# A 24-slot weight ring that also holds tables and norm vectors, whole matrices as loads, and a later scatter, in an encoder with a mixture of experts

## The edit

The ring has 24 slots. The mixer's constants, its gating masks, the scaled queries and keys and the norm vectors, which had buffers of their own, are put in slots. Layer 0 starts its ring at slot 0, layer 1 at slot 4; slots 0 to 3 hold, between the layers, the pooling windows with the scale, the pooling weights and two norms' vectors. The weights of a matrix are laid out so that a partition holds 8 neighbouring rows, and a load is a whole matrix of four units, except the first six matrices of layer 0 (two units a load), the two after those and the last one of layer 1 (one unit a load). TensorE reads the columns of gate, up and of the gathered tokens in groups of four with a step of eight. The scatter of an expert stands behind the first gate unit of the next expert; that of the last expert of a layer stays at the end. The vectors of norms 1 and 2 are loaded as one row, spread over the partitions by a matmul with a row of ones, and copied by ScalarE from PSUM to SBUF; the pooling scale is spread in the same way, and VectorE multiplies the pooling weights by it from PSUM before the pooling matmuls reuse those banks. Five small copies per routing of the gate values are gone.

```diff
-RING, UNIT = 20, 2048
-PAIR = 2
+RING, UNIT = 24, 2048
...
-EXPERT_UNITS = 12
+MATRIX_UNITS = 4
+EXPERT_UNITS = 3 * MATRIX_UNITS
...
-MIX_SLOT = (0, 1, 4, 5, 8, 10, 14, 16) + (0, 1, 4, 5) + (8, 10, 14, 16)
-SLOT_EARLY, SLOT_QK, SLOT_GLA, SLOT_BIAS, SLOT_PROB, SLOT_SOFT = 2, 6, 7, 9, 12, 13
-HIGH_SLOT, LOW_SLOT = (17, 11, 15), 18
-
-
-POOL_SLOT = tuple((TURN_UNITS + i) % RING for i in range(2))
-POOL_UNITS = len(POOL_SLOT)
-FIRST_SLOT = (0, (TURN_UNITS + POOL_UNITS) % RING)
+MIX_SLOT = (4, 5, 6, 7, 12, 13, 18, 20) + (4, 5, 6, 7) + (12, 13, 18, 20)
+SLOT_SCALED, SLOT_EARLY, SLOT_QK, SLOT_GLA, SLOT_BIAS, SLOT_UNUSED, SLOT_PROB, SLOT_SOFT = 0, 2, 8, 9, 10, 11, 14, 15
+HIGH_SLOT, LOW_SLOT = (22, 16, 17), 21
+SLOT_TABLES, SLOT_NORM0 = 19, 23
+
+
+
+POOL_UNITS = 2
+SLOT_WINDOWS, SLOT_W_POOL, SLOT_NORM1, SLOT_NORM2 = 0, 1, 2, 3
+BETWEEN_LOADS = (2, 1, 2, 2)
+SLOT_NORM3 = 4
+NORM_SLOT = (SLOT_NORM0, SLOT_NORM1, SLOT_NORM2, SLOT_NORM3)
+FIRST_SLOT = (0, MATRIX_UNITS)

...
+def pieces_of(layer):
+
+    for matrix in range(TURN_UNITS // MATRIX_UNITS):
+        units = MATRIX_UNITS
+        if layer == 0 and matrix < RING // MATRIX_UNITS:
+            units = 2
+        elif layer == 0 and matrix < RING // MATRIX_UNITS + 2 or layer == 1 and matrix == TURN_UNITS // MATRIX_UNITS - 1:
+            units = 1
+        for first in range(0, MATRIX_UNITS, units):
+            yield MATRIX_UNITS * matrix + first, units
+
+
+PIECES = [dict(pieces_of(layer)) for layer in range(2)]
...
         x_sb = sb("x_sb", [P, NT, D])
-        ln_par = sb("ln_par", [P, 2, 2, D])
+        norm_par = [ring[:, slot, :].rearrange("p (b n) -> p b n", b=2) for slot in NORM_SLOT]
...
-        gla_tmp = ln_par[:, :, :, :].rearrange("p a b n -> p (a b n)")
+        gla_tmp = ring[:, SLOT_SCALED:SLOT_SCALED + 2, :].rearrange("p s n -> p (s n)")
...
-            weights = [[A[w][layer].rearrange("e (u p k) n -> (e u) p k n", k=2 * PAIR, p=P)
-                        for w in ("w_gate", "w_up", "w_down")] for layer in range(DEPTH)]
+            weights = [[A[w][layer].rearrange("e (p k) n -> e p k n", p=P) for w in ("w_gate", "w_up", "w_down")]
+                       for layer in range(DEPTH)]
...
-                for j in range(0, TURN_UNITS, PAIR):
-                    e, part = divmod(j, EXPERT_UNITS)
-                    m, q = divmod(part, 4)
+                for j, units in PIECES[layer].items():
+                    matrix, q = divmod(j, MATRIX_UNITS)
+                    e, m = divmod(matrix, 3)
                     slot = moe_slot(layer, j)
                     if j >= RING:
-                        sp.wait_ge(unit_used, turn * TURN_UNITS + moe_used(layer, j + 1 - RING))
+                        sp.wait_ge(unit_used, turn * TURN_UNITS + moe_used(layer, j + units - 1 - RING))
                     elif first:
-                        first(slot)
+                        first(slot, units)
                     else:
-                        sp.wait_ge(unit_used, last_turn * TURN_UNITS + moe_used(layer, last_of_slot(layer, slot + 1)))
-                    src = weights[layer][m][(4 * e + q) // PAIR]
-                    dst = ring[:, slot:slot + 2, :].rearrange("p s (k n) -> p (s k) n", k=2)
-                    if alone(layer, j + 1):
-                        for i in range(PAIR):
-                            rows = slice(2 * i, 2 * i + 2)
-                            sp.dma_start(dst[:, rows, :], src[:, rows, :]).then_inc(landed[slot + i], 16)
-                    else:
-                        sp.dma_start(dst, src).then_inc(landed[slot], 16)
+                        sp.wait_ge(unit_used, last_turn * TURN_UNITS + moe_used(layer, last_of_slot(layer, slot + units - 1)))
+                    sp.dma_start(ring[:, slot:slot + units, :].rearrange("p s (k n) -> p (s k) n", k=2),
+                                 weights[layer][m][e][:, 2 * q:2 * (q + units), :]).then_inc(landed[slot], 16)
...
+                elif slot == SLOT_TABLES:
+                    sp.wait_ge(oT_psum, 4)
+                elif slot == SLOT_NORM0:
+                    sp.wait_ge(x_ready, NT)
...
-                elif slot != RING - 1:
+                elif slot != SLOT_UNUSED:
                     sp.wait_ge(gla_o_psum, NT)
...
-            def after_layer_0(slot):
-                if slot in POOL_SLOT:
-                    sp.wait_ge(unit_used, turns0 * TURN_UNITS + (MIX_UNITS + POOL_SLOT.index(slot) + 1))
+            def after_layer_0(slot, units):
+                if slot < MATRIX_UNITS:
+                    sp.wait_ge(x_ready, 3 * NT)
                 else:
-                    sp.wait_ge(unit_used, more0 * TURN_UNITS + moe_used(0, last_of_slot(0, slot)))
-
-            pool_units = ((pool_m, A["pool_windows"].rearrange("(s p) g t -> p s g t", p=P)),
-                          (ring[:, POOL_SLOT[1], :].rearrange("p (g k n) -> p g k n", g=4, k=2),
-                           A["w_pool"][0].rearrange("g (k p) n -> p g k n", p=P)))
-            for slot, (dst, src) in zip(POOL_SLOT, pool_units):
-                sp.wait_ge(unit_used, more0 * TURN_UNITS + moe_used(0, last_of_slot(0, slot)))
-                sp.dma_start(dst, src).then_inc(landed[slot], 16)
-            load_turn(1, turns0, None, lambda slot: after_layer_0(slot + 1))
+                    sp.wait_ge(unit_used, more0 * TURN_UNITS + moe_used(0, last_of_slot(0, slot + units - 1)))
+
+            sp.wait_ge(unit_used, more0 * TURN_UNITS + moe_used(0, last_of_slot(0, MATRIX_UNITS - 1)))
+            sp.dma_start(pool_m, A["pool_windows"].rearrange("(s p) g t -> p s g t", p=P)).then_inc(landed[SLOT_WINDOWS], 16)
+            sp.dma_start(scale_rows, A["pool_scale"][0].rearrange("(r n) -> r n", r=2)).then_inc(landed[SLOT_WINDOWS], 16)
+            sp.dma_start(w_pool, A["w_pool"][0].rearrange("g (k p) n -> p g k n", p=P)).then_inc(landed[SLOT_W_POOL], 16)
+            for i in (1, 2):
+                layer, which = divmod(i, 2)
+                for n, a in enumerate(("ln_g", "ln_b")):
+                    sp.dma_start(norm_par[i][0:1, n, :], A[a][layer, which:which + 1, :]).then_inc(landed[NORM_SLOT[i]], 16)
+            load_turn(1, turns0, None, after_layer_0)
             more1 = more_rounds_of(sp, 1)
             with sp.Fori(0, ROUNDS - 1) as r:
                 with sp.If(more1 > r):
                     load_turn(1, turns0 + r + 1, turns0 + r)
+            sp.wait_ge(unit_used, (turns0 + more1) * TURN_UNITS + moe_used(1, last_of_slot(1, SLOT_NORM3)))
+            for n, a in enumerate(("ln_g", "ln_b")):
+                sp.dma_start(norm_par[3][:, n, :], A[a][1, 1].partition_broadcast(P)).then_inc(norm3_in, 16)
             for t in range(NT):
...
-            def load_ln(i):
-                layer, which = divmod(i, 2)
-                for n, a in enumerate(("ln_g", "ln_b")):
-                    pool.dma_start(ln_par[:, i % 2, n, :], A[a][layer, which].partition_broadcast(P)).then_inc(ln_in[i], 16)
-
             pool.wait_ge(gla_o_psum, NT)
-            load_ln(0)
-            load_ln(1)
-            pool.wait_ge(oT_psum, 4)
-            pool.dma_start(pool_scale_sb, A["pool_scale"][0].partition_broadcast(P)).then_inc(pool_in, 16)
-            for i in (2, 3):
-                pool.wait_ge(x_ready, NT * (i - 1))
-                load_ln(i)
+            for n, a in enumerate(("ln_g", "ln_b")):
+                pool.dma_start(norm_par[0][:, n, :], A[a][0, 0].partition_broadcast(P)).then_inc(norm0_in, 16)
...
+            def fours(src, h):
+
+                return src.rearrange("p (n h k) -> p h n k", h=2, k=4)[:, h, :, :]
+
             def gather(m):
                 pe.wait_ge(pick_ready, m + 1)
                 for t in range(NT):
                     for h in range(2):
                         last = mm(bank[7][SLOTS * h:SLOTS * (h + 1), :], pick[:, t, :],
-                                  x_sb[:, t, HALF * h:HALF * (h + 1)], start=t == 0, stop=t == NT - 1)
+                                  fours(x_sb[:, t, :], h), start=t == 0, stop=t == NT - 1)
                 last.then_inc(gather_psum, 1)

...
-            def stream(dst, lhs, layer, unit0, turns0, layer_turn):
+            def stream(dst, lhs, layer, unit0, turns0, layer_turn, between=None, columns=True):

                 for q in range(4):
                     slot = moe_slot(layer, unit0 + q)
-                    if q % PAIR == 0:
-                        pe.wait_ge(landed[slot], moe_landed(layer, unit0 + q, turns0, layer_turn))
-                    elif alone(layer, unit0 + q):
+                    if unit0 + q in PIECES[layer]:
                         pe.wait_ge(landed[slot], moe_landed(layer, unit0 + q, turns0, layer_turn))
                     for kk in range(2):
                         k = 2 * q + kk
+                        weight = ring[:, slot, D * kk:D * (kk + 1)]
                         for h in range(2):
                             last = mm(dst[SLOTS * h:SLOTS * (h + 1), :], lhs[:, k % 4, SLOTS * (k // 4):SLOTS * (k // 4 + 1)],
```

(140 more changed lines are left out.)

## What the kernel has to compute

```python
def reference(x, ...):
    for layer in range(DEPTH):                      # DEPTH = 2
        if layer % 2 == 0:
            h = x @ w_in[i]
            o_gla = gla_mixer(...)                  # both directions, chunks of 64
            o_diff = diff_mixer(...)                # two softmax maps per head
            mix = concatenate([o_gla, o_diff]) @ w_out_mix[i]
        else:
            mix = pool_mixer(x, w_pool[j], pool_scale[j])
        x = layer_norm(ALPHA * x + mix, ln_g[layer, 0], ln_b[layer, 0])
        ffn = grouped_moe(x, w_router, router_bias, w_gate[layer], w_up[layer], w_down[layer])
        x = layer_norm(ALPHA * x + ffn, ln_g[layer, 1], ln_b[layer, 1])
    return x

def pool_mixer(x, w_pool, scale):
    pooled = window_sum / count - xg                # four groups, windows 2, 4, 8, 16
    y = einsum('bsgc,gcd->bsgd', pooled, w_pool)
    return y * scale

def grouped_moe(x, w_router, router_bias, w_gate, w_up, w_down):
    gates = ...                                     # best group, top 2 experts in it
    for e in range(16):
        h = silu(xt @ w_gate[e]) * (xt @ w_up[e])
        y = y + gates[:, e:e + 1] * (h @ w_down[e])
```

## Baseline

| What | Value |
|---|---|
| median of three runs | 1119.06 us (1118.76 to 1120.14) |
| the profiled execution's own time | 1119.85 us |
| its span | 1118.0 us |
| PE busy | 1025.6 us (92% of the span) |
| DVE busy / ACT busy | 259.1 us (23%) / 149.3 us (13%) |
| DMA moved | 432.18 MB, mean 387 GB/s |
| DMA from 250 to 350 us | 428 GB/s, PE busy 96.33 of 100 us |
| issue to landing of a 2 MB gate load, median | 26.4 us |
| TensorE clock, mean over the span | 0.964 of full |

### Its profile

How to read it: one execution, slowest core, us unless ns; L and a number is a source line. 1 busy time by engine, 2 the same in 40 slices (tenths; PEclk the granted TensorE clock), 3 DMA queues, 4 the chain that set the end, 5 groups by cost and what they waited for, 6 DMA issues and landing times.

```text
span 1118.0 us, 12362 instructions
## 1 busy us (share of the span) xinstructions
PE 1025.6 (92%) x5102; PEld 447.9 (40%) x5102; DVE 259.1 (23%) x566; ACT 149.3 (13%) x271; POOL 10.3 (1%) x24
## 2 busy tenths in 40 slices
PE   6999868999999999999999569999999999999995
PEld 5998653333333333333333433333333333333331
DVE  4666752111111111111111641111111111111114
ACT  6535520000000000000001121000000000000001
POOL 1000000000000000000000000000000000000000
PEclk9999887999999999999999859999999999999998
DMA  9735693999999999999999989999999999999993
GB/s 360 290 114 226 237 410 151 430 428 428 426 427 429 427 427 429 426 428 427 427 428 417 427 340 375 429 428 426 427 427 428 428 428 426 429 428 426 428 429 142
DMA packets 35049, 432.18 MB, mean 387 GB/s; under 512 B 3911, under 2 KB 5207, under 8 KB 8236
## 3 DMA queue, kind: packets, MB, share of 16 engines
q1 hardware_dynamic: 33276, 425.39, 90.4%
q0 software_dynamic: 1712, 5.92, 1.3%
HBM read 430.24 MB, written 1.06 MB: 386 GB/s over the span
## 4 chain that ended last, share of the span: by engine, by line
PE 82%; DMA 8%; DVE 7%; issue 1%; ACT 1%; DVEq 0%; SPq 0%
PE bank L862 55%; DMA ring<-w_up_dram 8%; PE bank L565 5%; PE bank L841 5%; PE bank L894 5%; PE bank L583 3%; PE bank L584 2%; PE bank L585 2%; DVE xT L1521 2%; DVE small L1401 1%; DVE x_sb L1407 1%; DVE x_sb L1415 1%; PE bank L952 1%; DMA ring<-x_T_dram 0%; PE bank L723 0%
## 5 line engine op out<-in xcount | busy, mean ns | idle before, releaser
L862 PE MATMUL bank<-ring,arena 128*64 128x512 f32 x2048 | 453.7, 600 | 5.7 <-DMA ring<-w_up_dram 3.7
L862 PEld LDWEIGHTS bank<-ring,arena 128*64 128x64 f32 x2048 | 145.5, 138 | 309.2 <-issue 303.0
L862 PE MATMUL bank<-ring,xT 128*64 128x512 f32 x1024 | 226.8, 595 | 0.0
L1515 DVE TENSOR_TENSOR xT<-xT,bank 128x512 f32<-128x512 f32 x32 | 22.0, 689 | 490.3 <-PE bank L862 490.3
L862 PEld LDWEIGHTS bank<-ring,xT 128*64 128x64 f32 x1024 | 70.6, 137 | 133.3 <-issue 128.6
L894 PE MATMUL bank<-xT,arena 64*128 64x512 f32 x256 | 63.6, 615 | 28.7 <-DVE xT L1521 28.7
L1164 ACT ACTIVATE xT<-bank 128x512 f32<-128x512 f32 x32 | 19.1, 597 | 494.0 <-PE bank L862 494.0
L981 ACT ACTIVATE arena<-bank 128x512 f32<-128x512 f32 (+3 forms) x71 | 34.0, 479 | 317.6 <-PE bank L841 274.8
L1521 DVE COPY xT<-bank 128x512 f32<-128x512 f32 x32 | 22.1, 692 | 213.0 <-PE bank L862 213.0
L841 PE MATMUL bank<-x_sb,arena 128*64 128x512 f32 x272 | 67.7, 620 | 0.0
L894 PEld LDWEIGHTS bank<-xT,arena 64*128 64x128 f32 x256 | 22.1, 186 | 72.0 <-DVE xT L1521 56.9
(11 more groups left out here) (191 smaller groups left out, 599.9 us busy)
## 6 DMA issues: line engine op xcount, KB each, us to landing
ring<-w_gate_dram SPq DMA_DIRECT2D x64, 2048.0 KB, 26.4
ring<-w_up_dram SPq DMA_DIRECT2D x64, 2048.0 KB, 25.8
ring<-w_down_dram SPq DMA_DIRECT2D x63, 2048.0 KB, 24.3
ring<-w_in_units_dram SPq DMA_DIRECT2D x12, 1024.0 KB, 13.9
ring<-w_out_units_dram SPq DMA_DIRECT2D x4, 1024.0 KB, 4.7
ln_par<-ln_g_dram POOLq DMA_DIRECT2D x4, 512.0 KB, 7.7
ln_par<-ln_b_dram POOLq DMA_DIRECT2D x4, 512.0 KB, 8.7
ring<-w_down_dram SPq DMA_DIRECT2D x2, 1024.0 KB, 41.2
```

The costliest lines, as they stand in the source:

```text
L862: last = mm(dst[SLOTS * h:SLOTS * (h + 1), :], lhs[:, k % 4, SLOTS * (k // 4):SLOTS * (k // 4 + 1)], ring[:, slot, D * kk + HALF * h:D * k ...
L1515: v.tensor_tensor(hidden, silu_g, bank[5][:, :], ALU.mult).then_inc(h_ready, 1)
```

## On the chip

Run time went up by 0.82%.

| | before | after |
|---|---|---|
| median, runs measured together | 1118.91 us (4 runs) | 1126.62 us (1126.34 to 1127.65, 4 runs) |
| span of the profiled execution | 1118.0 us | 1125.7 us |
| PE busy | 1025.6 us | 1043.8 us |
| DMA moved, packets | 432.18 MB, 35049 | 429.56 MB, 22531 |
| DMA rate from 350 to 450 us | 427 GB/s | 431 GB/s |

The kernel became slower: the ratio is 1.0082, with a 95% interval of 1.0064 to 1.0101. The prediction, 1117 us with a range of 1110 to 1123, was wrong, also in direction.

A forecast was written before the change was run, and what follows sets the result against it. The prediction took the DMA queue to set the end of the expert stages, and summed layer 0 -5.4, between the layers +6 and layer 1 -2.4 to -1.8 us from 1119.06: about 1117 us, 8 times in 10 between 1110 and 1123.

The forecast's parts named there:

- the stretch between the layers: From layer 0's last scatter to layer 1's first expert matmul: claimed to become slower by +6 us in all.
- the first norm's wait for its spread rows and their copies: Between the layers: the first norm waits for four spread rows and their copies, about +3.5 us.
- the scaling of the pooling weights ahead of the pooling: Between the layers: the scaling now stands ahead of the pooling, 2.3 us by a like operation.
- the queue sets the end: Expert stages: the DMA queue, 29.4 us an expert, is slower than TensorE, 27.17 us, so what counts is its end.
- the later scatter gives nothing: Experts: it hides 28.7 us of waits, 0.9 us an expert, leaving TensorE about 26.3 us; credited with nothing.
- the two bounds, the queue's and TensorE's: Per expert: 29.4 us for the DMA to load 12 units at 428 GB/s, against 27.17 us on TensorE.
- Four more slots: Ahead of each expert stage: four more slots fill while the queue idles, 9.8 us less to load.
- The two stages together: Expert stages of both layers: -5.4 us in layer 0 and -2.4 us in layer 1.
- The cost at the end of a stage: End of each layer's experts: the whole up matrix lands late, 7.04 us of matmuls follow instead of 3.65, +3.4 us.
- strided reads of the weights: TensorE in the experts: strided weight reads may cost up to 3 us an expert; given nothing, as the queue sets the end.

## Afterwards

### Why the prediction was wrong

**The step that failed is the stretch between the layers.** The prediction gave it +6 us: 3.5 for the first norm's wait for its spread rows and their copies, the rest for the scaling of the pooling weights ahead of the pooling. It measured +23.2 us (49.6 to 72.8 us, last scatter to first expert matmul), which is more than the 14.6 us that both expert stages gained, and so the kernel is slower. The main cause is the norm vectors that are spread over the partitions by matmuls and copied by ScalarE: with these vectors copied by the DMA instead, and all else of the change kept, the stretch is 54.0 us and the kernel takes 1108.14 us in place of 1126.62.

**Why the first norm's rows cost 14.8 us and not 3.5.** The chain of the changed kernel has it in two rows: 6.75 us in which TensorE starts nothing, and then 7.20 us of four matmuls, back to back, with the last copy and its hand-over 0.8 us behind them. The prediction's 3.5 us has no room for a TensorE that starts late, nor for one at half clock. What the clock cost is an estimate: eight records of another float32 matmul with 512 columns, the gather's, took 3.66 us at a granted clock of 0.50 and 1.72 us at 1.00. By that ratio the four matmuls would take 3.4 us at full clock, and the 14.8 us are 6.75 for the late start, 3.8 for the clock, and some 4.2 for what the prediction had priced at 3.5.

- TensorE started nothing for several us after the expert loop. From the end of its last scatter to its next matmul it took 6.75 us in the changed kernel, 7.38 with the norm vectors copied by the DMA, 6.73 with the scatter back at the end of its expert, and 6.48 with two units a load. What it was to work on was there: the load behind the rows in the queue had landed at 610.7 us in the changed kernel, where TensorE started at 614.95; and with the vectors copied by the DMA it needed only loads that were there at 600.1 us, and started at 613.86. The kernel before has the same loop, but TensorE had 9.0 us there to wait for VectorE's norm, which would hide such a gap. Each of the four gaps has one fetch of instructions in the DMA's records, whose engine they do not name. The Trainium skill, "Runtime: NRT & Kernel Launch", section "Instruction fetch mechanics", says that a taken branch to a page outside the window of a sequencer must wait for a DMA fetch of it. The trace agrees as far as it goes; what share of the gap is the fetch and what share the skipped rounds was not isolated.
- The clock fell in that gap. By stretch of the changed kernel, with PEclk third from the end:

```profile
595.00:608.00 13.00, 12.09 (x58) 4.46 (x54) 2.73 (x4) 2.26 (x3) 0.00 (x0) 1.00 1.05 427
608.00:615.00 7.00, 0.25 (x3) 0.05 (x1) 0.00 (x0) 0.00 (x0) 0.00 (x0) 0.83 0.98 419
615.00:623.00 8.00, 8.00 (x10) 3.16 (x11) 0.08 (x1) 2.60 (x5) 0.00 (x0) 0.50 1.04 444
```

  Full clock (2.4 GHz) before the gap, half (1.2 GHz) for all of the spreading. The Trainium skill, "TensorE: Matmul & The Clock Gate", "Part 1: The HAM clock gate", names the same two levels and an idle array as what brings the lower; the rows agree. In the kernel before the clock fell in the same place (0.65 of full over 618 to 628 us), but no extra matmuls stood on the path there.

**The pooling came 8.7 us later after the norm, not 2.5.** The second norm's rows are copied by ScalarE only after both deviations of the first norm, then come the two matmuls that spread the pooling scale (3.78 us at half clock) and only then the scaling of the pooling weights (2.36 us). With the norm vectors copied by the DMA this is +4.8 us, the price of the scale alone: two matmuls at half clock that start only when TensorE is out of its loop, and the scaling from PSUM ahead of the pooling.

**That the queue sets the end, so that the later scatter gives nothing, was wrong too.** With the scatter back at the end of its expert the kernel took 1137.76 us, 11.1 us more. In the traces 9.3 of 10.3 us lie in the expert stages; up to 3.6 us of it all may be chance of the clock. The prediction compared the two bounds, the queue's and TensorE's, before the ring grew. Then they lay close: TensorE waited 2.0 us for loads in layer 0 and 1.8 us in layer 1. Four more slots take 9.8 us off the queue's bound by the prediction's own count, and TensorE's old step of 27.17 us an expert is then the higher bound: with it TensorE waited for no load in either layer, and the stages were only 3.0 and 2.3 us shorter than before the change. It is the shorter step, 26.20 us, that let the larger ring show.

**The rest held in part.** The queue set the ends of both expert stages, earlier than before, and whole matrices took part of the gain back, 7.2 us by the run with two units a load (1119.45 us). The two stages together gained 14.6 us where 7.8 was forecast. The scatter is most of what the forecast lacked; the steady rate adds about 2 us in each layer (430 GB/s in place of 428 over 250 to 500 us, by an estimate over 400 us), and 2.9 us are layer 0's first matmuls at a higher clock. The cost at the end of a stage was put on the wrong load: the prediction had TensorE wait for the last up matrix, and the chain waits for the last gate (until 577.25 and 1082.80 us). It allowed strided reads of the weights up to 3 us an expert on TensorE; they cost nothing that shows, with 599 and 600 ns a record.

### What to carry to other kernels

Before work is given to an engine because it is idle in a stretch, look at what the idle time hid: here it hid 6.5 to 7.4 us after a loop and a fall of the clock, and four matmuls became a 14.8 us wait on the path. The DMA's copies of the norm vectors, 2 MB in all, cost nothing that shows (layer 1's experts took 435.0 us with them and 435.1 without), where the rows spread on chip cost 18.5 us. When two bounds lie within a few us of each other, a change that lowers one of them is priced against the other as it then stands, and not against itself.

### What the runs showed of the hardware that was not expected

- TensorE took 6.5 to 7.4 us from the last matmul in a loop with three skipped rounds of a long body to its first matmul behind it; VectorE left the same loop within 2.0 us (with the norm vectors copied by the DMA it idled 2.02 us between its last copy and the statistics, and what ended that was the scatter).
- Issuing a DMA took SyncE's queue up to 34 us. In the changed kernel the load of one 4 KB row held it for 32 us, while loads ahead of it had not yet landed; the next three rows took 0.25 us each. In the kernel before, the two gate loads in the same place, also right behind the pooling windows and weights, took 29.45 us. The DMA engines stayed busy meanwhile, at 432 GB/s in the changed kernel. In order of time, SyncE's queue in the changed kernel:

```profile
558.59 31.99 SPq L519 DMA_DIRECT2D ring<-ln_g_dram  x1
590.62 0.25 SPq L519 DMA_DIRECT2D ring<-ln_b_dram  x1
```

- Longer runs of bytes raised the steady rate by about 0.7%: 430 GB/s over 250 to 500 us with 4 MB loads, 427 with 2 MB loads in the same layout, at 22531 and 35062 packets a kernel.
- A moving operand that takes four elements in every eight was read as fast as a plain one (599 and 600 ns for 128x512).
